# First gate/up pair of an FFN phase moved to the last inner tile of the down product, with its banks, waits and token sums regrouped

**Trace summary.** How to read it: one execution, slowest core, us unless ns; L and a number is a source line. 1 busy time by engine, 2 the same in 40 slices (tenths; PEclk the granted TensorE clock), 3 DMA queues, 4 the chain that set the end, 5 groups by cost and what they waited for, 6 DMA issues and landing times. The chain is left out here.

```text
span 2198.4 us, 46171 instructions
## 1 busy us (share of the span) xinstructions
PE 2056.8 (94%) x15802; PEld 1958.1 (89%) x15802; DVE 1511.6 (69%) x2583; ACT 976.3 (44%) x2047; POOL 578.5 (26%) x485
## 2 busy tenths in 40 slices
PE   5899999999999899999989999999999989999995
PEld 5899999997678799999989999999966789999995
DVE  7883896443755895697779559754456578748967
ACT  5552454324644553354455325532255455524543
POOL 4320341202332340242133024212042233203302
PEclk9999999999999999999989999999999999999997
DMA  3233224531001124223313423344300012332242
GB/s 116 93 125 115 87 96 154 180 110 61 11 20 49 58 95 154 78 96 134 117 55 101 141 71 101 129 135 173 113 18 11 30 49 78 133 115 78 96 145 88
DMA packets 59490, 209.23 MB, mean 95 GB/s; under 512 B 6888, under 2 KB 8808, under 8 KB 58792
## 3 DMA queue, kind: packets, MB, share of 16 engines
q1 hardware_dynamic: 52416, 188.90, 26.4%
q10 hardware_dynamic: 6900, 18.10, 2.2%
HBM read 200.15 MB, written 7.41 MB: 94 GB/s over the span
## 5 line engine op out<-in xcount | busy, mean ns | idle before, releaser
L1150 DVE SCALAR_TENSOR_TENSOR w_lo<-raw,w_hi 128x512 fp32r<-128x512 f32 (+2 forms) x309 | 350.1, 1138 | 191.5 <-ACT w_hi L674 191.1
L674 ACT ACTIVATE w_hi<-raw 128x512 fp32r<-128x512 f32 (+2 forms) x309 | 224.0, 732 | 212.2 <-PE banks L1591 169.5
L1617 PE MATMUL banks<-xg_hi,w_hi 128*128 128x272 f32 x1008 | 296.2, 294 | 14.9 <-DVE x L1372 6.6
L1617 PE MATMUL banks<-xg_lo,w_hi 128*128 128x272 f32 x1008 | 294.0, 292 | 0.0
L1617 PE MATMUL banks<-xg_hi,w_lo 128*128 128x272 f32 x1008 | 293.7, 291 | 0.0
L1070 POOL TENSOR_TENSOR w_sum<-raw 128x512 f32<-128x512 f32 x84 | 112.8, 1343 | 648.5 <-PE banks L1617 338.6
L1617 PE MATMUL banks<-t_hi,v_hi 128*128 128x272 f32 x672 | 203.1, 302 | 38.0 <-DVE up L1301 33.3
L1617 PEld LDWEIGHTS banks<-xg_hi,w_hi 128*128 128x128 f32 x1008 | 194.0, 192 | 17.0 <-issue 10.8
L1617 PE MATMUL banks<-t_hi,v_lo 128*128 128x272 f32 x672 | 195.9, 292 | 0.0
L1617 PE MATMUL banks<-t_hi,w_hi 128*128 128x272 f32 x672 | 194.0, 289 | 1.5 <-DVE w_lo L1150 1.5
L1617 PE MATMUL banks<-t_lo,v_hi 128*128 128x272 f32 x672 | 195.2, 290 | 0.0
(11 more groups left out here) (215 smaller groups left out, 5344.8 us busy)
## 6 DMA issues: line engine op xcount, KB each, us to landing
raw<-w_stream SPq DMA_DIRECT2D x356, 512.0 KB, 3.9
mla_quv<-w_mla ACTq DMA_DIRECT2D x2, 2048.0 KB, 10.2
bias<-bias_in ACTq DMA_DIRECT2D x2, 1698.5 KB, 6.7
x<-x_in SPq DMA_DIRECT2D x4, 272.0 KB, 6.9
x<-x_in ACTq DMA_DIRECT2D x4, 272.0 KB, 7.0
av_out<-vt ACTq DMA_DIRECT2D x2, 544.0 KB, 2.7
ak_out<-ak ACTq DMA_DIRECT2D x2, 544.0 KB, 4.0
ckv_out<-ckv ACTq DMA_DIRECT2D x2, 544.0 KB, 3.2
```

The lines of the kernel that those rows point to most:

```text
L674: nc.scalar.activation(hi, from_, ACT.Copy).then_inc(hi_split, 1)
L1150: nc.vector.scalar_tensor_tensor(lo, from_, 1.0, hi.bitcast(f32), ALU.mult, ALU.subtract).then_inc(lo_split, 1)
L1617: done = mm(banks[:, bank, 0:HALF], w[:, wk], v[k], start=fresh and k == 0 and step == 0, stop=k == KD // 2 - 1 and step == 2, skip_group_ ...
```

**Starting point.**

| | before |
|---|---|
| time, median of 3 runs | 2204.04 us (2198.66 to 2204.3) |
| profiled execution: its own time | 2200.22 us |
| profiled execution: span | 2198.4 us |
| TensorE (PE) busy | 2056.8 us, 94% |
| VectorE (DVE) busy | 1511.6 us, 69% |
| ScalarE (ACT) busy | 976.3 us, 44% |
| GpSimd (POOL) busy | 578.5 us, 26% |
| mean granted TensorE clock | 0.974 |

**Reference program.**

```python
def half_ffn(x, g, w_gu, w_down):
    gate, up = jnp.split(rmsnorm(x, g) @ w_gu, 2, axis=-1)
    return x + FFN_RESIDUAL * ((jax.nn.silu(gate) * up) @ w_down)
...
    for l in range(DEPTH):
        ...
        xp = half_ffn(xp, ffn1_norm[l], ffn1_w_gu[l], ffn1_w_down[l])
        ...
        xp, sp = token_mix(xp, pos_p, None, *mix_w)
        ...
        xp = half_ffn(xp, ffn2_norm[l], ffn2_w_gu[l], ffn2_w_down[l])
        ...
    y_prompt = rmsnorm(xp, final_norm)
```

**Patch.** Hidden tiles of an opening phase are renumbered, so that the whole pair is tile 10, the last inner tile of the down product, and the others are tiles 0 to 9. The parked pair is finished in the last pair's cycle instead of ahead of pair 9. The whole pair is put in banks 0, 1, 6 and 7 instead of 6, 1, 0 and 4; its first product waits for the last read but one, its second product for the last. The norm's sum stands right behind the whole pair for FFN2 and behind the pair that follows for FFN1, and the wait for the parked copy behind it. The token sums of FFN2 are made in three groups (tile 0, tile 1, tiles 2 and 3), the first two beside the output jobs, and the splits of A12 and A22 come after the last output job. For FFN2 the reciprocal is moved ahead of the C11 read, for FFN1 behind the C22 read. The start of a second phase also waits for all reads but the last before its first two products, and for the last one behind them. Amounts of matrix work do not change.

```diff
     return p % PHASES == 0
 
 
+def tile_of(p, n):
+
+    return (n - 1) % PAIR_N if opens(p) else n
+
+
 def first_units(p):
-    return [("up", p, 0, role) for role in (("A11", "A12", "A21", "A22") if opens(p) else ("A11", "A12", "S1", "S2", "S4"))]
+    return [("up", p, 0, role) for role in (("A11", "A21", "A12", "A22") if opens(p) else ("A11", "A12", "S1", "S2", "S4"))]
 
 
 def after_down(p):
...
 
             return part if isinstance(tile, int) else part.unsqueeze(1)
 
-        C22_BANK = 4
         X_OF, Y_OF, Z_OF = (0, 2), (1, 3), (6, 7)
         SUM_PAIR = 2
+        WHOLE_BANKS = (X_OF[0], Y_OF[0], Z_OF[0], Z_OF[1])
 
         S_BANKS, T_BANKS = (0, 1, 2), (4, 5)
...
         LATE_Y = (5, 6, 7)
 
         NORMS = 3
+        GROUPS_OF_SUMS = ((0, 0), (1, 1), (2, 3))
 
         SPLIT_UQ = {EXTRA_AT[EXTRA.index(("uq", h, 0))] - 2: h for h in range(BH)}
 
...
+                first, last = GROUPS_OF_SUMS[group]
+                act.wait_ge(made, nth(made, l, t_count(1, last)))
+                nc.scalar.activation(t_hi[:, t, first:last + 1, :], t_sum[:, t, first:last + 1, :], ACT.Copy).then_inc(done, last + 1 - first)
+
             def park(l, p):
 
...
             def up_open(l, p):
-                bulk = p == PHASES
-                if bulk:
-                    bulk_hi(l, 1, 0, t1_made, t1_hi_set)
+                if p == PHASES:
+                    group_hi(l, 2, t1_made, 0, t1_hi_set)
                 make_hi(l, ("up", p, 1, "A11"))
-                make_hi(l, ("up", p, 1, "S1"))
-                make_hi(l, ("up", p, 1, "A12"))
-                if bulk:
-                    bulk_hi(l, 1, 1, t2_made, t2_hi_set)
-                make_hi(l, ("up", p, 1, "S2"))
-                make_hi(l, ("up", p, 1, "S4"))
-                if bulk:
-                    bulk_hi(l, 1, slice(2, 4), t4_made, t34_hi_set)
+                if p == PHASES:
+                    group_hi(l, 2, t2_made, 1, t2_hi_set)
+                    group_hi(l, 2, t4_made, slice(2, 4), t34_hi_set)
+                for role in ("S1", "A12", "S2", "S4"):
+                    make_hi(l, ("up", p, 1, role))
                 park(l, p)
+                if p == PHASES:
+                    root(l, N_UP2)
                 copy_s1(l, p, 1, 0)
+                copy_p5(l, p, 1, 0)
                 make_hi(l, ("up", p, 1, "S3"))
-                copy_p5(l, p, 1, 0)
                 make_hi(l, ("up", p, 2, "A11"))
-                root(l, N_UP2 if p >= PHASES else N_UP1)
                 make_hi(l, ("up", p, 1, "A22"))
                 make_hi(l, ("up", p, 2, "A12"))
                 make_hi(l, ("up", p, 2, "S1"))
                 copy_u2(l, p, 1, 0)
+                if p == 0:
+                    root(l, N_UP1)
                 make_hi(l, ("up", p, 2, "S2"))
+
+            def parked_hi(l, p):
                 act.wait_ge(parked_scaled, nth(parked_scaled, l, p // PHASES + 1))
                 nc.scalar.activation(parked[:, 0, :], parked[:, 0, :], ACT.Silu).then_inc(parked_silu, 1)
-
-            def parked_hi(l, p):
                 act.wait_ge(parked_made, nth(parked_made, l, p // PHASES + 1))
-                nc.scalar.activation(h_hi[:, 0, :], parked[:, 1, :], ACT.Copy).then_inc(parked_hi_set, 1)
+                nc.scalar.activation(h_hi[:, tile_of(p, 0), :], parked[:, 1, :], ACT.Copy).then_inc(parked_hi_set, 1)
 
             def up_begin(l, p):
                 copy_s1(l, p, 0, 0)
...
                 make_hi(l, ("down", p, 2))
                 silu(l, p, PAIR_N - 1, 0)
+                if opens(p):
+                    parked_hi(l, p)
                 make_hi(l, ("down", p, 3))
-                hidden_hi(l, p, PAIR_N - 1, 0, PAIR_N - 1)
+                hidden_hi(l, p, PAIR_N - 1, 0, tile_of(p, PAIR_N - 1))
...
                         gained_hi(m, gains[:, g:g + 1])
+                        for unit in first_units(PHASES)[2:]:
+                            make_hi(l, unit)
                     square(l, N_WIN, j)
+                    if j in (3, 5):
+                        group_hi(l, j // 4, t1_made, 0, t1_hi_set)
+                        group_hi(l, j // 4, t2_made, 1, t2_hi_set)
+                        group_hi(l, j // 4, t4_made, slice(2, 4), t34_hi_set)
                     if j == 1:
                         make_hi(l, ("out", OUT_CHUNKS - 1))
                     elif j == 3:
                         make_hi(l, first_units(PHASES)[0])
                     elif j == 5:
-                        for unit in first_units(PHASES)[1:]:
-                            make_hi(l, unit)
+                        make_hi(l, first_units(PHASES)[1])
                 ffn(l, 1)
 
...
 
             every_tile = range(KD // 2)
 
+            def group_sums(l, group):
+
+                first, last = GROUPS_OF_SUMS[group]
+                tiles, count, size = slice(first, last + 1), t_count(1, last), last + 1 - first
+                columns = gains[:, G_FFN2:G_FFN2 + KD]
+                dve.wait_ge(b_set, nth(b_set, l, count))
+                nc.vector.tensor_tensor(t_sum[:, 0, tiles, :], b_first[:, tiles, HALF:T], b_first[:, tiles, 0:HALF], ALU.subtract).then_inc(t1_made, size)
+                for kk in range(first, last + 1):
+                    k = KD // 2 + kk
+                    nc.vector.scalar_tensor_tensor(t_sum[:, 2, kk, :], x[:, k, HALF:T], columns[:, k:k + 1], b_first[:, kk, HALF:T],
+                                                   ALU.mult, ALU.subtract).then_inc(t3_made, 1)
+                dve.wait_ge(t3_made, nth(t3_made, l, count))
+                nc.vector.tensor_tensor(t_sum[:, 1, tiles, :], t_sum[:, 2, tiles, :], b_first[:, tiles, 0:HALF], ALU.add).then_inc(t2_made, size)
+                dve.wait_ge(t2_made, nth(t2_made, l, count))
+                for kk in range(first, last + 1):
+                    k = KD // 2 + kk
+                    nc.vector.scalar_tensor_tensor(t_sum[:, 3, kk, :], x[:, k, 0:HALF], columns[:, k:k + 1], t_sum[:, 1, kk, :],
+                                                   ALU.mult, ALU.subtract).then_inc(t4_made, 1)
+
+            def group_lo(l, group, step):
+
+                first, last = GROUPS_OF_SUMS[group]
+                tiles, count, size = slice(first, last + 1), t_count(1, last), last + 1 - first
+                if step == 0:
+                    dve.wait_ge(t1_hi_set, nth(t1_hi_set, l, count))
+                    sums_lo(0, tiles, t1_set, size)
+                elif step == 1:
+                    dve.wait_ge(t4_made, nth(t4_made, l, count))
+                    dve.wait_ge(t2_hi_set, nth(t2_hi_set, l, count))
+                    sums_lo(1, tiles, t2_set, size)
+                else:
+                    dve.wait_ge(t34_hi_set, nth(t34_hi_set, l, count))
+                    sums_lo(slice(2, 4), tiles, t34_set, size)
+
             def up_open(l, p):
 
                 begin = [("up", p, 1, role) for role in ("A11", "S1", "A12", "S2", "S4")]
-                if p == PHASES:
-                    bulk_sums(l, 1, gains[:, G_FFN2:G_FFN2 + KD], begin[0:3], begin[3:5])
-                else:
-                    for unit in begin:
-                        make_lo(l, unit)
+                for i, unit in enumerate(begin):
+                    make_lo(l, unit)
+                    if p == PHASES and i < 3:
+                        group_lo(l, 2, i)
                 for s in (c11_read, c12_read, c22_read, c21_read, h_made, h_set):
                     dve.sem_inc(s, 1)
                 dve.sem_inc(gate_scaled, 2)
                 third_sum(l, p, 1)
                 make_lo(l, ("up", p, 1, "S3"))
                 make_lo(l, ("up", p, 2, "A11"))
+                if p == PHASES:
+                    reciprocal_root(l, N_UP2)
                 read_c11(l, p, 1, 0)
+                if p == PHASES:
+                    scale_c11(l, p, 1, 0)
                 make_lo(l, ("up", p, 1, "A22"))
                 make_lo(l, ("up", p, 2, "A12"))
                 make_lo(l, ("up", p, 2, "S1"))
                 third_sum(l, p, 2)
-                reciprocal_root(l, N_UP2 if p >= PHASES else N_UP1)
-                scale_c11(l, p, 1, 0)
-                dve.wait_ge(parked_read, nth(parked_read, l, p // PHASES + 1))
+                if p == 0:
+                    up_cycle(l, p, 1, first_norm=N_UP1)
+                    up_cycle(l, p, 2)
+
+            def parked_hidden(l, p):
+
+                count, tile = p // PHASES + 1, tile_of(p, 0)
+                dve.wait_ge(parked_read, nth(parked_read, l, count))
                 nc.vector.tensor_tensor(parked[:, 0, :], parked[:, 0, :], rstd[:, :], ALU.mult).then_inc(parked_scaled, 1)
-
-            def parked_hidden(l, p):
-
-                count = p // PHASES + 1
                 dve.wait_ge(parked_silu, nth(parked_silu, l, count))
                 nc.vector.tensor_tensor(parked[:, 1, :], parked[:, 1, :], parked[:, 0, :], ALU.mult).then_inc(parked_made, 1)
                 dve.wait_ge(parked_hi_set, nth(parked_hi_set, l, count))
```

(79 more changed lines are left out.)

**Outcome.** Faster: a run takes 1.3% less time than it did.

| | before | after |
|---|---|---|
| time, median of 4 runs each | 2201.35 us (2198.22 to 2204.3) | 2171.54 us (2167.93 to 2176.42) |
| ratio to before, 95% interval | | 0.9866 [0.9839, 0.9894] |
| span of the profiled execution | 2198.4 us | 2171.1 us |
| its TensorE (PE) busy, idle | 2056.8, 141.6 us | 2050.0, 121.1 us |
| its ScalarE (ACT) busy | 976.3 us | 1013.9 us |

The account below looks back on a forecast made before the run. TensorE, 94% busy, was taken to bound the kernel, so only its own waits could be saved. Terms of 23, 5, 4, 4 to 5 and 7 us summed to 43, taken as 40: 2204 - 40 = 2164 us, range 2149 to 2183.

Parts of the forecast that it names:

- the two FFN2 openings: Start of FFN2 in both layers: TensorE waits 14.7 us at each; 11 to 12 us saved at each, 23 us together.
- the parked pair's 7 us: Parked work in a late cycle costs 1.9 us, and 0.6 us in three phases; beside the last pair it hides: 7 us.
- That TensorE's own waits bound the time: Whole kernel: TensorE is 94% busy, so the kernel ends when its stalls end; only its own waits can be saved.
- the split wait would start TensorE about 2 us sooner: FFN2 openings: splitting the bank wait, 4.1 us for the last output sum, starts TensorE about 2 us sooner.
- took 8 us off for it: FFN2 openings: VectorE stays dense, so 8 us of the 20 at each are left unsaved.
- the clock: FFN2 openings: the granted clock stands near half speed after the stalls, some 5 us more at each.
- The earlier reciprocal in FFN2: FFN2 openings: with group sums done during the output stage, it cuts most of the 5.9 us wait for C22.
- FFN1: 5 us in layer 0 and 4 us in layer 1: Layer 0: C22 read no longer behind the 3.5 us reciprocal, 5 us; layer 1: 6.2 us wait split, 4 us with clock.
- The split of layer 1's first wait: Layer 1's FFN1: 24 matmuls (3 us) go ahead of the last read in the 6.2 us wait; 4 us with the clock.
- The second phases, 4 to 5 us: Ahead of second phases: the four waits of 1.7 us mostly go, 4 to 5 us.
- The 0.56 us for `u`: Parked work inside a late cycle costs 0.6 us more in three phases, counted within the parked pair's 7 us.
- The slower case: Openings: moved sums and later A12 and A22 splits hold VectorE and ScalarE, stalling TensorE longer: 2215 us; chance of slower 0.04.

**Why the prediction was right, and its gain too large by a third.**

The forecast was 40 us, from 2204 to 2164, out of a sum of 43; 29.8 us were measured. The main cause of the gain: the change takes away and shortens waits of TensorE at the starts of the phases. In the profiles TensorE's idle time fell from 141.6 to 121.1 us, and its matmuls took 6.8 us less. Waits for VectorE's read of the result C22 (it writes `up`, and TensorE needs the bank again) fell from 33.3 to 16.9 us, those for the parked copy from 7.4 to 0.2, those before second phases from 6.6 to none, and the first one of layer 1's FFN1 (the layers are 0 and 1) from 6.2 to 2.8; against that, waits for low parts of weights rose by 9.0 us and those for the copy `p` by 4.4.

The missing part has two main causes of about one size. The forecast had no term for 28 more activation table loads on ScalarE: an added one-column Silu removed them, and the kernel took 2157.42 us (ratio 0.9807 to the kernel before) against 2171.54 us (0.9866), 13 us less, of which 11 show in the two profiles. And the term of the two FFN2 openings was too large by about 10 us even with these loads gone. The two together are more than what is missing, as other terms came out above their forecast (layer 1's FFN1 most, see the table). The profiles give the savings by place, in us. Each stretch ends with the wait for the copy `u` at a phase's end; it starts with the run (FFN1, layer 0), with the opening's first matmul (FFN2), or with the wait for `u` of the phase before (the others). Of the forecast, the parked pair's 7 us are shared out evenly over the four openings.

| | forecast | the change | with the added Silu |
|---|---|---|---|
| FFN1, layer 0 | 6.8 | 2.6 | 6.0 |
| the two FFN2 | 26.5 | 13.2 | 16.5 |
| FFN1, layer 1 | 5.8 | 4.8 | 9.1 |
| four second phases | 4 to 5 | 6.3 | 5.2 |

The rest of the run, outside these stretches, differs by under 2 us in all.

**That TensorE's own waits bound the time** was right. Undoing single parts of the change cost 13 us for the split first waits (2182.95 us), 10 us for the order of FFN2's norm (2179.51 us), 9 us for the groups of token sums (2178.79 us) and nothing for the order of FFN1's norm (2172.34 us); differences in us here are those of the ratios to the kernel before, times about 2200 us. Such a difference is known to about 7 us, so 9 and 10 are little more than that, and it is the waits in the traces that back them. Putting the parked work back, in a kernel free of the added loads, cost 15 us. No one part makes the result.

**The two FFN2 openings, 23 us forecast** was the largest term and was mis-sized: each waited 14.7 us before and 9.4 us after (in layer 1), so about 5.3 us of waiting each; from its first matmul to the wait for `u` at the phase's end, each opening phase of FFN2 became 6.5 to 6.7 us shorter, and that holds the parked pair's share too. The forecast took 11 to 12 us for each. One step that failed was that the split wait would start TensorE about 2 us sooner. The wait was 4.1 us before and after: the token sums of tile 1, newly beside the output jobs, keep VectorE from reading output 6 until 3.2 us behind the last output matmul, where it was 0.9. With the sums taken out of there that wait was 0.6 us, but 6.1 us of waiting for low parts of weights came in its place. And with the first wait whole again the opening waited 9.5 us instead of 9.4: VectorE's chain sets the opening's length, not TensorE's start. The forecast named VectorE as dense there and took 8 us off for it, and still counted the earlier start. The other step that failed was the clock: the forecast put some 5 us of slower matmuls to each opening, but TensorE's busy time in the same stretch fell by only 0.6 and 1.3 us, as a wait of 4.1 us still stands ahead of it (granted clock 0.66 behind it).

**The earlier reciprocal in FFN2** was right as a term, but not by the forecast's reason alone. With the norm put back the C22 wait was 5.3 us instead of 1.3, and the opening waited 13.4 us instead of 9.4. The wait for the parked copy (3.7 us before) did not come back with it, nor with the sums in one group; which other part took it away was not tried.

**FFN1: 5 us in layer 0 and 4 us in layer 1.** In layer 0 the C22 wait fell from 5.85 to 1.01 us as forecast, but a wait of 3.51 us for the copy of P5 replaced it: that copy stands behind the Silu of the gate in ScalarE's order, and the Silu waits for the late reciprocal. VectorE, ScalarE and TensorE of the changed kernel at layer 1's FFN1 show the chain, from the reciprocal to the matmul that waits:

```profile
1116.59 3.54 DVE L1174 RECIPROCAL rstd<-rstd 128x544 f32<-128x544 f32 x1
1120.22 0.80 DVE L1214 TENSOR_TENSOR banks<-banks,rstd 128x272 f32<-128x272 f32 x2
...
1121.15 1.28 ACT L736 ACT_TABLE_LOAD   x1 [5.04 <-DVE banks L1214]
1122.44 0.40 ACT L736 ACTIVATE gate<-banks 128x272 f32<-128x272 f32 x1
...
1123.05 0.39 ACT L723 ACTIVATE p<-banks 128x272 f32<-128x272 f32 x1
...
1123.60 0.59 PE L1684 MATMUL banks<-xg_hi,w_hi 128*128 128x272 f32 x1 [3.51 <-ACT p L723]
```

Layer 1 had such a C22 wait too (4.72 us), which the forecast did not see; it became 1.01 and 3.51 us. With FFN1's norm in its old place the kernel took 2172.34 us against 2171.54, so this part of the change is worth nothing as it stands; 1.28 us of each 3.51 us are a table load. The split of layer 1's first wait did what was forecast: 6.24 us became 1.70 and 1.08, and 1.18 came later, 2.3 us net in waits.

**The second phases, 4 to 5 us**, were right: at each of four starts the waits of 1.66 us for the last read and of 0.89 us for C22 became one of 1.24 us, 1.3 us less, 5.2 us in all.

**The parked pair, 7 us**, was right in mechanism and missed its price: the failed step is that the loads which the move brings were put at nothing. Four waits of 1.86 us ahead of pair 9 vanished (7.4 us), and in layer 0 the granted clock of the stretch from 140 to 160 us went from 0.91 to 1.00. The 0.56 us for `u`, which the forecast put down to the parked work too, stayed: it stands at the end of all eight phases, before and after. But the parked Silu had been the last table user ahead of the loop of pairs. Without it the square root's table stands at the loop's entry and the Silu's at its end, and the trace has a load at the first copy and one at the Silu in every pass. That the two tables are the reason is an inference, which the added Silu bears out: with it ahead of the loop both loads are gone. 32 loads of 1.28 us replaced four; twelve waits of 0.60 us and 1.3 us at each FFN1 opening came of it, 9.8 us of waits, and 13 us in the time of the whole run. ScalarE is busy for less than half of the run, and only what spilled over to TensorE cost anything: 9.8 us of waits for 41 us of loads. In a kernel without these loads, putting the parked pair's work back cost 15 us (0.9877 against 0.9807), so the move itself gains more than was forecast, and its loads took nearly all of that.

For the price of a switch of tables the Trainium skill, ScalarE: Activation LUTs, section "What ACT_TABLE_LOAD costs", states about 1283 ns for a load and about 1380 ns of drain. The traces agree on the load (1283 ns in every group) and show no such drain where ScalarE had work queued: in layer 1's FFN1 a copy ran from 1112.74 us for 0.62 us, the load behind it started at 1113.38, and the next copy at 1114.68.

**The slower case**, 2215 us, in which the sums and later splits hold VectorE and ScalarE, did happen in part (the 4.1 us that stayed, 3.4 and 3.8 us for low parts in the two FFN2 openings), but those stalls stayed below what the rest of the change had freed.

**What to carry to other kernels.**

When an activation function is moved out of the code ahead of a loop, count the table loads of the next trace by line: here the loop, which was left with different tables at its entry and at its end, had two loads in every pass, and one tiny activation of the loop's own function ahead of it took them out (13 us of 2171). Splitting a first wait pays where the engine behind it has work ready (1.3 us of 1.66 in each second phase) and nothing where another engine's chain sets the stage (0.1 us of 2.2 in an FFN2 opening); undo it alone to learn which it is. When work is moved beside an earlier stage, look at what stands behind it in the same engine's order: 2.35 us of work on the sums, behind 1.71 us of waiting for ScalarE, stood ahead of a read and cancelled the earlier start that the split wait was for.

**What the runs showed of the hardware that was not expected.**

- A plain copy had a table load in front of it, 16 times in the run, 1.28 us each, although the same copy ran without one in the same code before; it went away when a Silu ran ahead of the loop.
- After the 4.1 us wait of the FFN2 opening the granted clock was 0.66 over the next stretch (1760 to 1765 us, between the two levels of 1.2 and 2.4 GHz), and 0.60 from 1125 to 1130 us, behind the 3.51 us wait for `p`. Behind a wait of 0.60 us it stood at 1.00 (1839 to 1844 us). Waits of one length did not always have one effect: in the kernel before, behind the 1.86 us ahead of pair 9, it was 0.66 in both FFN1 (151 to 156 and 1222.5 to 1227.5 us) and 1.00 in both FFN2. The same 15802 matmuls were busy for 2056.8 us before, 2050.0 after and 2047.2 us with the added Silu; the kernels with fewer long waits had the shorter matmuls, though the kernel with FFN1's norm put back had 2044.4 us with no fewer, and one kernel's runs differ too (8.5 us for the changed one).
